# The forgetting stage scores up to three blocks ahead, and the page gates are set up in the projection

## The chip, the cores and the metric

The kernel runs on one core of one Trainium2 chip. The time is device microseconds (us) of the program from its start to its end, the median of several executions. Profile rows come from one execution of the same program, taken by the hardware profiler. Engines: PE multiplies matrices, DVE, ACT and POOL work on vectors, SP issues most of the DMA transfers. Each engine runs its own instructions in the order in which they are written, and waits at semaphores for the others.

## The reference

One decoder layer for two groups with shared weights: a prompt of 2048 tokens, and 8 samples that add one token each to a past of 4096 tokens, which lies in pages of 128. The layer projects the normed input to all mixers at once, runs three mixers (dilated windows, forgetting attention, Mamba-2), projects back, and applies a convolutional feed-forward part and a final norm. What this change touches is the forgetting attention (`fox`): 4 heads of 64, scores shifted by sums of log gates.

```python
def fox_prompt(q, k, v, logf):
    cum = jnp.cumsum(logf, axis=1).transpose(0, 2, 1)
    ...
        s = jnp.einsum('bqhe,bkhe->bhqk', qb, k) * SCALE
        s = s + cq[..., :, None] - cum[:, :, None, :]
        s = jnp.where(causal, s, NEG_INF)
        return jnp.einsum('bhqk,bkhe->bqhe', jax.nn.softmax(s, axis=-1), vf)

def fox_decode(q, k, v, logf, kv_pool, logf_pool, page_table):
    past = kv_pool[page_table]
    lf_past = logf_pool[page_table].reshape(b, S, H)
    suffix = lax.cumsum(lf_past, axis=1, reverse=True) - lf_past
    s_past = jnp.einsum('bthe,bshe->bhts', q, past[:, :, 0]) * SCALE
    s_past = s_past + suffix.transpose(0, 2, 1)[:, :, None, :] + cn[..., :, None]
    ...
```

The suffix sums of `lf_past` over each sample's 32 pages are what is called the page gates here (`rest`).

## The kernel before

The program is a row of stages; each ends before the next begins. `project` (0 to about 611 us of the profile) multiplies the normed input (17 tiles of 128 tokens, in two halves) with all columns, 14 blocks of columns in all (two rounds over the columns), in 119 steps. A step is one token tile with one block of columns: 24 matmuls, since each of 8 chunks is done as three products of values split into a high and a low part (`pj_w_hi`, `pj_w_lo`, `pj_h_hi`, `pj_h_lo`). ACT rounds the weights of the next block to the high part, DVE subtracts for the low part (L3364), chunk by chunk during the block before. SP brings weights (L3204) and stores each finished row block (L3214), and in between, near step 103, the inputs of the next stage: `fox.load` with the constants (L166), the first head's queries (L167), keys and values.

`fox_stage` (about 611 to 1017 us) does two things beside each other. Prompt: for each head, four blocks of 512 queries; block number b = 0 to 15 has 4, 8, 12, 16, then 16, 12, 8, 4 slots and so on (one slot a key tile of 128), 160 slots. In a slot, PE computes the scores twice: with queries as rows (`fp_s`, L901 to L904), of which DVE takes the maximum (L711) and ACT the sum of exponentials (L804), for the block that comes next; and with keys as rows (`fp_t`, L921 to L924) for the block at hand, of which ACT makes probabilities that PE multiplies with the values (L941). When the last maximum of a block is known, DVE writes `m_tok` (L717, L718), PE turns it (L956), and the block may begin. At places given by tables (`scores_at`, `parts_at`) the slots also turn parts of q and k (L882) from `q_tok` and `k_tok`, of which there is one buffer each, loaded by SP for the next head (L433, L430).

Samples: SP fetches pages of keys and values (L409), 4 pages a quarter, POOL multiplies with the query (L470), DVE sums, PE and ACT finish. Before that the page gates are set up: POOL gathers them (L458), PE transposes (L609), DVE copies and sums (L487 to L490), PE multiplies with triangles (L619, L621), DVE copies to `rest` (L497) and adds (L503, L508). These steps stand at slots 2 to 9. `SET_UP = 9` is the slot at which the rest of the set-up is done; SP fetches more than the first 28 pages only after it.

The order is written out by hand: each engine's program loops over blocks and slots, and a generator (`beside.until(slot)`) puts the samples' steps between. The last stage, `channel_mixer`, normalises y in groups and stores it; SP then stores `s_gate`, and a block of its own (`finish`) stores `p_edge`.

Of the kernel before, what the change touches and what calls it, by code (L numbers as in the profile page):

```python
# [20 lines left out]
P = 128  # L21
# [109 lines left out]
class FoxInputs:  # L131


    AUG, QB, H = 4, 512, B_HEADS

    def __init__(self, ctx, nc, consts):
# [3 lines left out]
        def sem(name):  # L140
# [13 lines left out]
        self.q_more = sb("q_more", [P, 3, self.QB], F32R)  # L154
        self.m_tok = sb("m_tok", [P, 2, 4, H, AUG], F32R)
        self.table = sb("table", [1, DEC * PAGES], I32)
        (self.consts_landed, self.q_landed, self.k_landed, self.v_landed, self.table_landed, self.lf_ready, self.cum_mm,
         self.aug_ready, self.fixed, self.patterned, self.zeroed) = (sem(n) for n in (
             "consts_landed", "q_landed", "k_landed", "v_landed", "table_landed", "lf_ready", "cum_mm",
             "aug_ready", "fixed", "patterned", "zeroed"))  # L160
# [11 lines left out]
    def fill(self, pool):  # L172
        for r in range(3):
            pool.memset(self.q_more[0:HD, r].bitcast(F32), 0.0).then_inc(self.zeroed, 1)

    def rates(self, v, gates):
# [9 lines left out]
        v.wait_ge(self.zeroed, 3)  # L186
        for r in range(3):
            v.tensor_copy(self.q_more[0:H * AUG, r], self.pattern[:, 0:1].to_broadcast([H * AUG, self.QB])
                          ).then_inc(self.fixed, 1)
# [23 lines left out]
def fox_stage(nc, area, load_next, inputs, pa, consts_d, gates, mb, index_d, kv_d, logf_pool_d, logf_s_d, lf_landed, logf_stored):  # L213
# [4 lines left out]
    QB = 512  # L218
    AUG = 4
# [11 lines left out]
    for b in range(NBLK - 1):  # L231
        within = {4: 4 if size[b + 1] == 8 else 3, 8: 7, 12: 10, 16: 14}[size[b]]
        for n in range(size[b + 1]):
            scores_at.setdefault((b, n * within // size[b + 1]), []).append(n)
# [7 lines left out]
    for b in range(NBLK - 2):  # L242
        parts_at[b, 1] = [("q", b + 2)]
# [25 lines left out]
    SET_UP = 9  # L269
# [4 lines left out]
    with ExitStack() as ctx:  # L274
# [6 lines left out]
        def sem(name):  # L281
# [8 lines left out]
        q_both = sb("q_both", [P, 3, QB], F32R)  # L290
# [3 lines left out]
        neg = sb("neg", [P, 2, 4, 4])  # L294
        den = sb("den", [P, 2, 4, 4])
        scale = sb("scale", [P, 2, 4, 4])
# [5 lines left out]
        index = sb("index", [P, 2], I32)  # L302
# [3 lines left out]
        q_own = sb("q_own", [P, DEC, F])  # L306
# [3 lines left out]
        rest = sb("rest", [P, DEC, H, PAGES])  # L310
# [14 lines left out]
        page_sum = sb("page_sum", [P, 2, H])  # L325
        spare = area[:]
        lf_row = spare[:, 0:1024].rearrange("p (k c) -> p k c", k=2)
        lfT = spare[:, 1024:2048].rearrange("p (k c) -> p k c", k=2)
        page_sum_b = spare[:, 2048:3072].rearrange("p (k h c) -> p k h c", k=2, h=H)
        k_own = spare[:, 4096:6144].rearrange("p (b f) -> p b f", b=DEC)  # L330
        out_dec = q_own[:, 0:2]
# [32 lines left out]
        top_turned, diag_ready, lf_turned, lfT_ready, sums_ready, rest_mm, rest_ready = (sem(n) for n in (  # L364
            "top_turned", "diag_ready", "lf_turned", "lfT_ready", "sums_ready", "rest_mm", "rest_ready"))
        own_mult, setup_done, rest_read = sem("own_mult"), sem("setup_done"), sem("rest_read")
# [21 lines left out]
        def _(sp):  # L388
# [3 lines left out]
            sp.dma_start(q_own[:], bcast(pa.tensor, BQ, [[COLS_A, DEC], [1, F]])).then_inc(own_landed, 16)  # L392
# [25 lines left out]

            for n in range(7):
                fetch(n)  # L420
            fetched = 7
            for b, (h, q) in enumerate(blocks):
                for i in range(size[b]):
# [3 lines left out]
                    for g in range(H - 1):  # L427
                        if (b, i - 1) == keys_done[g]:
                            sp.wait_ge(part_turned, part_no["k", g, 3])
                            sp.dma_start(k_tok[:], head(BK, g + 1)).then_inc(k_landed, 16)  # L430
                    if i == 2 and b % 4 == 1 and h + 1 < H:
                        sp.wait_ge(part_turned, part_no["q", b + 2])
                        sp.dma_start(q_tok[:], head(BQ, h + 1)).then_inc(q_landed, 16)  # L433
                        sp.wait_ge(valued, first_group[4 * h])
                        sp.dma_start(v_tok[:, (h + 1) % 2], head(BV, h + 1)).then_inc(v_landed, 16)
                    if slot == SET_UP + 1:
                        sp.wait_ge(setup_done, 1)
                    if slot == SLOTS // 2:
                        load_next(sp)
                    while slot > SET_UP and fetched < NQ and (  # L440
# [13 lines left out]
        def decode_pool(pool):  # L454
            pool.dma_start(index[:], index_d).then_inc(lf_landed, 16)
            pool.wait_ge(lf_landed, 16)
            for k in range(2):
                pool.indirect_dma_start(lf_row[:, k], None, logf_pool_d,  # L458
                                        bass.IndirectOffsetOnAxis(ap=index[:, k:k + 1], axis=0)).then_inc(lf_landed, 16)
            yield 2  # L460
            pool.wait_ge(own_landed, 16 * (4 + COLS))
            pool.tensor_tensor(k_own, q_own[:], k_own, ALU.mult).then_inc(own_mult, 1)

            def product(a, k):
                n = a * QUARTS + k
                pool.wait_ge(page_landed[n % RING], 16 * QUART * (n // RING + 1))
                if n >= 2:
                    pool.wait_ge(reduced, n - 1)
                for pair in (slice(0, 2), slice(2, 4)):
                    last = pool.tensor_tensor(prod[:, n % 2, pair], quarter(n)[:, pair, 0],  # L470
                                              q_own[:, a // 2:a // 2 + 1].to_broadcast([P, 2, F]), ALU.mult)
# [9 lines left out]
        def decode_vector(v):  # L481
            dve.link(v, v.memset(mask4[:], 0.0))
            v.sem_inc(mask_set, 1)
            for k in range(2):
                yield 3 + k
                v.wait_ge(lf_turned, k + 1)
                v.tensor_copy(lfT[:, k], e_ps[:]).then_inc(lfT_ready, 1)  # L487
            v.wait_ge(lf_landed, 48)
            dve.link(v, v.reduce_sum(page_sum[:], lf_row.rearrange("p k (n h) -> p k h n", h=H), AX.X))
            v.tensor_copy(page_sum_b, page_sum[:].unsqueeze(3).to_broadcast([P, 2, H, P])).then_inc(sums_ready, 1)  # L490
            yield 7
            v.wait_ge(own_landed, 16 * (4 + COLS))
            for k in range(2):
                if k:
                    yield 8
                v.wait_ge(rest_mm, k + 1)
                v.tensor_copy(rest[:, 4 * k:4 * k + 4].rearrange("p b h g -> p h b g"),  # L497
                              e_ps[:].rearrange("p (h b g) -> p h b g", h=H, g=PAGES)).then_inc(rest_read, 1)
            v.wait_ge(rest_read, 2)
            dve.link(v, v.memset(e_o, 0.0))  # L500
            v.sem_inc(rest_ready, 1)
            yield SET_UP
            dve.link(v, v.tensor_tensor(rest[:].rearrange("p b h g -> p (b h) g"),  # L503
# [96 lines left out]
        def decode_tensor(pe):  # L600
            yield 2
            pe.wait_ge(consts_landed, 16)
            pe.wait_ge(lf_landed, 48)
            for k in range(2):
                if k:
                    yield 4
                    pe.wait_ge(lfT_ready, 1)
                for h in range(H):
                    last = pe.transpose(e_ps[:, h * P:(h + 1) * P],  # L609
                                        lf_row[:, k].rearrange("p (n h) -> p h n", h=H)[:, h], ident)  # L610
                last.then_inc(lf_turned, 1)
            yield 6
            pe.wait_ge(lfT_ready, 2)
            pe.wait_ge(sums_ready, 1)
            for k in range(2):
                if k:
                    yield 8
                    pe.wait_ge(rest_read, 1)
                pe.matmul(e_ps[:], consts[:, TRI_GT], lfT[:, k], start=True, stop=False)  # L619
                for h in range(H):  # L620
                    last = pe.matmul(e_ps[:, h * P:(h + 1) * P], page_sum_b[:, k, h], consts[:, PAGE_AFTER],  # L621
                                     start=False, stop=(h == H - 1))
                last.then_inc(rest_mm, 1)

# [36 lines left out]
        def _(pool):  # L661
# [4 lines left out]
            for b in range(NBLK):  # L666
                for i in range(size[b]):
                    beside.until(first[b] + i)
                    if i == 2 and 3 <= b + 2 < NBLK:

                        pool.wait_ge(turned, first[b])
                        to = blocks[b + 2][0]
                        pool.tensor_copy(q_more[0:AUGS, (b + 2) % 3], pattern[:, to:to + 1].to_broadcast([AUGS, QB])
# [8 lines left out]
        def _(v):  # L682
            beside = Beside(decode_vector(v))

            def low(kind, *at):
# [4 lines left out]
                if kind == "q":  # L690
                    r = at[0] % 3
# [8 lines left out]
            def maximum(b, n):  # L700
                q, (j, k) = blocks[b][1], tiles_in[b][n]
                w = QB if k < q else (j + 1) * P
                if n == 0:

# [5 lines left out]
                v.wait_ge(scored, first[b] + n + 1)  # L710
                last = v.reduce_max(neg[:, b % 2, j, k:k + 1], s_ps[:, (first[b] + n) % 3, 0:w], AX.X, negate=True)  # L711
                last.then_inc(maxed, 1)
                if n == size[b] - 1:
                    v.wait_ge(maxed, first[b + 1])
                    dve.link(v, v.tensor_reduce(top[:, b % 2], neg[:, b % 2, :, 0:q + 1], AX.X, ALU.min))
                    h = blocks[b][0]
# [3 lines left out]
                    v.tensor_tensor(scale[:, b % 2, :, 0:q + 1], top[:, b % 2].unsqueeze(2).to_broadcast([P, 4, q + 1]),  # L720
                                    neg[:, b % 2, :, 0:q + 1], ALU.subtract).then_inc(scale_in, 1)

            def denominators(b):
# [3 lines left out]
                dve.link(v, v.tensor_tensor(scale[:, b % 2, :, 0:q + 1], scale[:, b % 2, :, 0:q + 1],  # L727
                                            den[:, b % 2, :, 0:q + 1], ALU.mult))
# [1794 lines left out]
def channel_mixer(nc, carried, h2_d, x2_d, w_up_d, w_down_d, small_d, final_w_d, edge, y_p_d, y_s_d, s_gate_d):  # L2523
# [12 lines left out]
    with ExitStack() as ctx:  # L2536
# [80 lines left out]
        def _(sp):  # L2617
# [102 lines left out]
            for m in range(YT, YT + second.yt):  # L2720
                store_y(m)
# [950 lines left out]
```

## Time and profile before

| | |
|---|---|
| median of 3 runs | 3110.17 us (3109.69 to 3111.78) |
| the profiled execution's own time | 3106.94 us |
| its span, first to last instruction | 3105.2 us |
| mean granted clock of PE | 0.977 |

The profile belongs to a run of 3106.94 us; what is worked out from its rows is a difference against that time and is then set on the median. L numbers are lines of the kernel before; lines of the changed kernel are named as such.

### The profile page before, as it was taken

Reading aid. Unit: us, or ns where it says so; the run is one execution under the profiler, and the core shown is the slowest. Engines: PE = TensorE matmul, PEld = TensorE weight load, DVE = VectorE, ACT = ScalarE, POOL = GpSimd, SP = SyncE. Lnnn points to the kernel's source line nnn. Section 1 sums busy time; section 2 is a strip of 40 time slices with the busy share of each in tenths; the row PEclk is TensorE's granted clock in tenths of the full one; section 3 lists DMA queues with packets and bytes.
Section 4 is the critical chain, followed back from the end, with each engine's and each line's share of the span. In section 5 each row is a group of like instructions: output and inputs, shape, how many; then the busy total and the mean of one; then the engine's idle time right before and its main releaser. Section 6 shows DMA issues by size and latency. Waiting matters only on the chain. (4 is left out here: it accounts for less than half of the span.)

```text
span 3105.2 us, 44498 instructions
## 1 busy us (share of the span) xinstructions
PE 2927.2 (94%) x15777; PEld 2464.5 (79%) x15777; DVE 1611.8 (52%) x3051; ACT 967.0 (31%) x2010; POOL 759.6 (24%) x570
## 2 busy tenths in 40 slices
PE   8999999979889899879979999999998999999997
PEld 5888889845455799768779999999996888888886
DVE  5113311268677788757555554455557444444445
ACT  4223321256565456533331111222113111111112
POOL 4001100035444355422202211112221111122210
PEclk9999999989899999989989999999999999999999
DMA  4555334567775443267551111111113411111101
GB/s 142 177 204 183 114 136 142 134 183 221 207 202 155 136 125 96 73 199 226 198 204 41 41 41 65 58 41 41 41 55 128 144 41 41 41 54 54 54 14 56
DMA packets 237238, 349.80 MB, mean 113 GB/s; under 512 B 75321, under 2 KB 172122, under 8 KB 231119
## 3 DMA queue, kind: packets, MB, share of 16 engines
q1 hardware_dynamic: 236151, 325.40, 33.5%
q0 software_dynamic: 944, 22.61, 2.0%
q8 instruction: 75, 1.23, 0.2%
q14 instruction: 68, 0.56, 0.1%
HBM read 283.14 MB, written 93.97 MB: 121 GB/s over the span
## 5 line engine op out<-in xcount | busy, mean ns | idle before, releaser
L2746 POOL TENSOR_TENSOR cm_dn_lo<-cm_dn_raw,cm_dn_hi 128x1024 fp32r<-128x1024 f32 x44 | 108.3, 2482 | 975.5 <-ACT cm_dn_hi L2795 975.5
L3483 PE MATMUL pj_acc<-pj_w_hi,pj_h_hi 128*128 128x480 f32 (+3 forms) x896 | 334.5, 373 | 0.9 <-DVE pj_h_lo L3358 0.9
L3484 PE MATMUL pj_acc<-pj_w_lo,pj_h_hi 128*128 128x480 f32 (+3 forms) x896 | 332.9, 372 | 0.0
L3485 PE MATMUL pj_acc<-pj_w_hi,pj_h_lo 128*128 128x480 f32 (+3 forms) x896 | 332.7, 371 | 0.0
L3039 PE MATMUL cm_g_ps<-cm_h_hi,cm_up_hi 128*128 128x344 f32 (+1 forms) x880 | 310.5, 353 | 11.2 <-DVE cm_h_lo L2851 10.9
L3041 PE MATMUL cm_g_ps<-cm_h_hi,cm_up_lo 128*128 128x344 f32 (+1 forms) x880 | 309.1, 351 | 0.0
L3039 PE MATMUL cm_u_ps<-cm_h_hi,cm_up_hi 128*128 128x344 f32 (+1 forms) x880 | 308.3, 350 | 0.0
L3040 PE MATMUL cm_g_ps<-cm_h_lo,cm_up_hi 128*128 128x344 f32 (+1 forms) x880 | 308.3, 350 | 0.0
L3041 PE MATMUL cm_u_ps<-cm_h_hi,cm_up_lo 128*128 128x344 f32 (+1 forms) x880 | 308.1, 350 | 0.0
L3040 PE MATMUL cm_u_ps<-cm_h_lo,cm_up_hi 128*128 128x344 f32 (+1 forms) x880 | 307.2, 349 | 0.0
L3364 DVE TENSOR_TENSOR pj_w_lo<-area,pj_w_hi 128x480 fp32r<-128x480 f32 (+3 forms) x112 | 75.6, 697 | 381.8 <-ACT pj_w_hi L3320 381.8
L2739 POOL TENSOR_TENSOR cm_up_lo<-area,cm_up_hi 128x2048 fp32r<-128x2048 f32 x42 | 195.4, 4654 | 176.7 <-ACT cm_up_hi L2771 176.7
L2874 DVE TENSOR_SCALAR area<-area 128x344 f32<-128x344 f32 (+2 forms) x110 | 54.2, 493 | 331.4 <-ACT area L2788 189.7
L2784 ACT ACTIVATE area<-cm_g_ps 128x344 f32<-128x344 f32 (+1 forms) x110 | 55.1, 511 | 511.2 <-PE cm_g_ps L3041 511.0
L3039 PEld LDWEIGHTS cm_g_ps<-cm_h_hi,cm_up_hi 128*128 128x128 f32 x880 | 166.3, 189 | 36.1 <-issue 21.0
L3483 PEld LDWEIGHTS pj_acc<-pj_w_hi,pj_h_hi 128*128 128x128 f32 x896 | 169.6, 189 | 23.1 <-issue 3.9
L3484 PEld LDWEIGHTS pj_acc<-pj_w_lo,pj_h_hi 128*128 128x128 f32 x896 | 169.3, 189 | 17.6
L3485 PEld LDWEIGHTS pj_acc<-pj_w_hi,pj_h_lo 128*128 128x128 f32 x896 | 169.2, 189 | 17.5
L3297 ACT ACTIVATE area<-pj_acc,area 128x480 f32<-128x480 f32 (+6 forms) x119 | 76.1, 640 | 339.8 <-PE pj_acc L3485 262.4
L3040 PEld LDWEIGHTS cm_g_ps<-cm_h_lo,cm_up_hi 128*128 128x128 f32 x880 | 166.4, 189 | 15.9
L3041 PEld LDWEIGHTS cm_g_ps<-cm_h_hi,cm_up_lo 128*128 128x128 f32 x880 | 166.4, 189 | 15.8
L3041 PEld LDWEIGHTS cm_u_ps<-cm_h_hi,cm_up_lo 128*128 128x128 f32 x880 | 165.5, 188 | 15.9
(460 smaller groups left out, 6526.7 us busy)
## 6 DMA issues: line engine op xcount, KB each, us to landing
area<-in_w_up SPq DMA_DIRECT2D x44, 1024.0 KB, 6.6
fp_kv_low<-in_fox_kv SPq DMA_DIRECT2D x168, 256.0 KB, 3.0
area<-in_fox_kv SPq DMA_DIRECT2D x88, 256.0 KB, 2.9
cm_dn_raw<-in_w_down SPq DMA_DIRECT2D x44, 512.0 KB, 3.6
out_s_win<-in_cache POOLq DMA_DIRECT2D x8, 2047.0 KB, 8.6
proj_a<-area SPq DMA_DIRECT2D x48, 240.0 KB
sp_raw<-proj_b SPq DMA_DIRECT2D x16, 640.0 KB, 4.0
area<-in_w_a SPq DMA_DIRECT2D x10, 960.0 KB, 6.9
```

The source lines that it names most:

```text
L2739: pool.tensor_tensor(up_lo[:, s], up_raw[:, s], up_hi[:, s].bitcast(F32), ALU.subtract).then_inc(up_ready, 1)
L2746: pool.tensor_tensor(dn_lo[:, s], dn_raw[:, s], dn_hi[:, s].bitcast(F32), ALU.subtract).then_inc(dn_ready, 1)
L2784: act.activation(gate[:, s, HALO + at[b]:HALO + at[b + 1]], g_ps[:, b, 0:H.widths[b]], ACT.Copy).then_inc(gate_ready, 1)
L2874: dve.link(v, v.tensor_scalar(conv[:, 0:ws], gate[:, s, at[b]:at[b] + ws], taps[0], tap_b, ALU.mult, ALU.add))
L3039: pe.matmul(out, hi, h_hi[:, k, cs], start=(k == 0), stop=False)
L3040: pe.matmul(out, hi, h_lo[:, k, cs], start=False, stop=False)
L3041: last = pe.matmul(out, lo, h_hi[:, k, cs], start=False, stop=(k == KT - 1))
L3297: act.activation(row[0:m, n % ROWS, 0:wide], acc[0:m, n % BANKS, 0:wide], ACT.Copy, scale=rstd[0:m, t:t + 1]).then_inc(evac, 1)
L3364: v.tensor_tensor(w_lo[:, j % 2, k, 0:n], w_raw[:, k, 0:n], w_hi[:, j % 2, k, 0:n].bitcast(F32), ALU.subtract).then_inc(w_ready, 1)
L3483: pe.matmul(out, h_hi[:, k, place(t)], w_hi[:, j % 2, k, 0:wide], start=(k == 0), stop=False)
L3484: pe.matmul(out, h_hi[:, k, place(t)], w_lo[:, j % 2, k, 0:wide], start=False, stop=False)
L3485: last = pe.matmul(out, h_lo[:, k, place(t)], w_hi[:, j % 2, k, 0:wide], start=False, stop=(k == KT - 1))
```

## The change

Four things are changed.

1. Scores of a block may stand up to three blocks ahead of it. `q_both` and `q_more` have four buffers (`QS`) instead of three, `neg`, `den` and `scale` four instead of two. A rule sets the slot of each score backwards from block 11 to block 5; only what stands in blocks 6 to 11 moves. In scores a slot, blocks 6 to 10: before `[1,1,0,1,0,1,0,0]`, `[2,1,1,0]`, `[2,2,2,2]`, `[2,2,2,1,2,2,1,0]`, `[2,2,1,2,1,2,2,1,2,1,0,0]`; now `[1,1,1,1,1,1,1,2]`, `[1,1,2,1]`, `[1,2,1,1]`, `[2,1,1,2,1,1,2,1]`, `[1,2,1,1,2,1,2,1,2,1,0,0]`.
2. The parts of q stand a block earlier for this, so the next head's queries are loaded at slot 3 of a head's first block (before: slot 2 of its second) and turned at slot 1 of its second block (before: of its third).
3. The page gates' gathers, transposes, sums and triangles are done in `project`, behind steps 104 to 107, in the bank `pj_sum`; `SET_UP` is 5. The sample's queries `q_own` are loaded one by one into two buffers, beside one load of all for the own key. The gates' temporaries move to `area`.
4. At the end the y norms are done in two groups instead of three, `p_edge` and `s_gate` are stored ahead of y, and the block `finish` is gone.

```diff
@@ class FoxInputs
+    def pages_tensor(self, pe, landed):
+        H, consts = self.H, self.consts
+        pe.wait_ge(self.consts_landed, 16)
+        pe.wait_ge(landed, 48)
+        for k in range(2):
+            if k:
+                yield
+                pe.wait_ge(self.lfT_ready, 1)
+            for h in range(H):
+                last = pe.transpose(self.bank[:, h * P:(h + 1) * P],
+                                    self.lf_row[:, k].rearrange("p (n h) -> p h n", h=H)[:, h], consts[:, IDENT])
+            last.then_inc(self.lf_turned, 1)
+        yield
+        pe.wait_ge(self.lfT_ready, 2)
+        pe.wait_ge(self.page_sums_ready, 1)
+        for k in range(2):
+            if k:
+                yield
+                pe.wait_ge(self.rest_read, 1)
+            pe.matmul(self.bank, consts[:, TRI_GT], self.lfT[:, k], start=True, stop=False)
+            for h in range(H):
+                last = pe.matmul(self.bank[:, h * P:(h + 1) * P], self.page_sum_b[:, k, h], consts[:, PAGE_AFTER],
+                                 start=False, stop=(h == H - 1))
+            last.then_inc(self.rest_mm, 1)
+
+    def pages_vector(self, v, dve, landed):
+        H = self.H
+        for k in range(2):
+            if k:
+                yield
+            v.wait_ge(self.lf_turned, k + 1)
+            v.tensor_copy(self.lfT[:, k], self.bank).then_inc(self.lfT_ready, 1)
+            if k == 0:
+                v.wait_ge(landed, 48)
+                dve.link(v, v.reduce_sum(self.page_sum[:], self.lf_row.rearrange("p k (n h) -> p k h n", h=H), AX.X))
+                v.tensor_copy(self.page_sum_b, self.page_sum[:].unsqueeze(3).to_broadcast([P, 2, H, P])
+                              ).then_inc(self.page_sums_ready, 1)
+        for k in range(2):
+            yield
+            v.wait_ge(self.rest_mm, k + 1)
+            v.tensor_copy(self.rest[:, 4 * k:4 * k + 4].rearrange("p b h g -> p h b g"),
+                          self.bank.rearrange("p (h b g) -> p h b g", h=H, g=PAGES)).then_inc(self.rest_read, 1)
@@ fox_stage
-    for b in range(NBLK - 2):
-        parts_at[b, 1] = [("q", b + 2)]
+    parts_at[0, 1], parts_at[0, 2] = [("q", 2)], [("q", 3)]
+    for b in range(1, NBLK - QS + 1):
+        parts_at[b, 1] = [("q", b + QS - 1)]
@@ SP
+            load_q(0), load_q(1)
             for n in range(7):
                 fetch(n)
...
+                    if i == 3 and b % 4 == 0 and h + 1 < H:
+                        sp.wait_ge(part_turned, part_no["q", b + 3])
+                        sp.dma_start(q_tok[:], head(BQ, h + 1)).then_inc(q_landed, 16)
                     if i == 2 and b % 4 == 1 and h + 1 < H:
-                        sp.wait_ge(part_turned, part_no["q", b + 2])
-                        sp.dma_start(q_tok[:], head(BQ, h + 1)).then_inc(q_landed, 16)
@@ project, DVE's loop over the steps
+                if n == page_step + 2:
+                    v.wait_ge(squared, ALL_TILES)
+                    v.wait_ge(summed, ALL_TILES)
+                if n >= page_step + 2:
+                    next(paging, None)
@@ project, PE's loop over the steps (page_step is 103)
+                if n == page_step + 1:
+                    pe.wait_ge(mean_ready, ALL_TILES)
+                if n >= page_step + 1:
+                    next(paging, None)
@@ channel_mixer
-        norms = ([(0, YT)], [(0, 4), (4, 6), (6, 8)])
+        norms = ([(0, YT)], [(0, 4), (4, 8)])
```

DVE's program, last third of the projection. Before, the low parts of the last two blocks' weights (428 columns, 8 chunks each) stand in a row, then the gates' arithmetic:

```order
L3364 TENSOR_TENSOR pj_w_lo<-area,pj_w_hi 128x430 x8
L3364 TENSOR_TENSOR pj_w_lo<-area,pj_w_hi 128x428 x16
L3392 TENSOR_TENSOR area<-area,pj_bias 128x170
L3393 TENSOR_SCALAR area<-area 128x17x4
L3394 TENSOR_SCALAR pj_mag<-area 128x170
```

DVE's program of the changed kernel at the same place (L224 copies the transposed gates out of the bank, L233 the finished ones):

```order
L3412 TENSOR_TENSOR pj_w_lo<-area,pj_w_hi 128x428 x9
L224 COPY pj_sq<-pj_sum 128x512
L227 TENSOR_REDUCE fp_page_sum<-pj_hs 128x8
L228 COPY area<-fp_page_sum 128x1024
L3412 TENSOR_TENSOR pj_w_lo<-area,pj_w_hi 128x428 x2
L224 COPY pj_sq<-pj_sum 128x512
L3412 TENSOR_TENSOR pj_w_lo<-area,pj_w_hi 128x428
L233 COPY fp_rest<-pj_sum 128x4x4x32
L3412 TENSOR_TENSOR pj_w_lo<-area,pj_w_hi 128x428 x2
L233 COPY fp_rest<-pj_sum 128x4x4x32
L3412 TENSOR_TENSOR pj_w_lo<-area,pj_w_hi 128x428 x2
```

The first copy now stands behind nine of the sixteen chunks: the eight of the last block but one and the first of the last.

PE's program of the changed kernel between two steps of the projection, behind step 105 and behind step 106, where before one step followed the other directly:

```order
L3543 MATMUL pj_acc<-pj_w_hi,pj_h_lo 128x428
L202 MATMUL pj_sum<-sp_consts,pj_hs 128x128 x4
L3541 MATMUL pj_acc<-pj_w_hi,pj_h_hi 128x428
...
L3543 MATMUL pj_acc<-pj_w_hi,pj_h_lo 128x428
L212 MATMUL pj_sum<-pj_sq,sp_consts 128x512
L214 MATMUL pj_sum<-sp_consts,area 128x128 x4
L3541 MATMUL pj_acc<-pj_w_hi,pj_h_hi 128x428
```

The four transposes (L202) and the five matmuls (L212, L214) now stand in the row of the projection's matmuls, once more each at the neighbouring steps.

SP's program, where the 28 page fetches of the forgetting stage end. Before (`fp_q_tok` is the next head's queries, `mix_b<-fp_o_tok` the store of a block):

```order
L408 ISA x2
L409 ISA
L409 DMA fp_kv_low<-in_fox_kv 128x512
L433 DMA fp_q_tok<-proj_a 128x16x64
L435 DMA fp_v_tok<-proj_a 128x16x64
L417 DMA mix_b<-fp_o_tok 128x4x64
L430 DMA fp_k_tok<-proj_a 128x16x64
L408 TENSOR_LOAD fp_table
```

And in the changed kernel, the two loads ahead of the first fetch and the end of the 28:

```order
L465 DMA fp_q_own<-proj_a 128x256 x2
L483 TENSOR_LOAD fp_table
...
L484 DMA fp_kv_low<-in_fox_kv 128x512
L509 DMA fp_q_tok<-proj_a 128x16x64
L512 DMA fp_v_tok<-proj_a 128x16x64
L483 TENSOR_LOAD fp_table
L483 ISA x2
L484 ISA
L484 DMA area<-in_fox_kv 128x512
```

The queries' load still follows the 28 fetches; the part that needs it stands a block earlier in PE's program, and the store and the keys' load now follow the next 16 fetches.

## Rows read from the trace of the kernel before

**Rows 1.** The page, busy time, share and instructions by engine

```profile
PE 2927.2 (94%) x15777; PEld 2464.5 (79%) x15777; DVE 1611.8 (52%) x3051; ACT 967.0 (31%) x2010; POOL 759.6 (24%) x570
```

**Rows 2.** Stretches: length, busy time (instructions) by engine, PEclk, DMA share, GB/s

```profile
420.00:611.00 191.00, 188.20 (x926) 173.55 (x924) 30.41 (x79) 40.27 (x72) 0.00 (x0) 1.00 0.42 126
802.00:905.00 103.00, 84.77 (x526) 51.67 (x526) 73.95 (x165) 63.31 (x168) 44.68 (x39) 0.93 0.69 192
```

**Rows 3.** One projection step and the stretches around one PE stall, PE alone

```profile
542.30:547.00 4.70, 4.70 (x25) 1.00 1.02 315
...
663.30:671.50 8.20, 0.00 (x0) 0.56 0.39 104
671.50:674.90 3.40, 3.36 (x13) 0.56 0.71 242
```

**Rows 4.** ACT's timeline, projection: start, duration, operation [idle before, its end]

```profile
532.98 0.62 ACT L3297 ACTIVATE area<-pj_acc,area 128x430 f32<-128x430 f32 x1 [4.07 <-PE pj_acc L3485]
...
557.11 0.56 ACT L3320 ACTIVATE pj_w_hi<-area 128x428 fp32r<-128x428 f32 x1 [9.25 <-DMA area<-in_w_b]
```

**Rows 5.** DVE's timeline, same stretch

```profile
557.70 0.60 DVE L3364 TENSOR_TENSOR pj_w_lo<-area,pj_w_hi 128x428 fp32r<-128x428 f32 x1 [32.41 <-ACT pj_w_hi L3320]
```

**Rows 6.** The load of the constants: line, then issue to landing

```profile
L166 SPq DMA_DIRECT2D sp_consts<-in_consts x1: 918/918/918, 535.3 to 535.3; - x1
...
DMA to landing us min/median/max: 12.8/12.8/12.8
```

**Rows 7.** PE's timeline, start of the fox stage

```profile
639.97 0.75 PE L609 MATMUL fp_e<-sp_consts,area 128*128 128x128 f32 x4
644.48 0.60 PE L882 MATMUL fp_z<-sp_consts,fp_q_tok 128*64 128x128 f32 x4
645.94 1.10 PE L619 MATMUL fp_e<-area,sp_consts 128*128 128x512 f32 x2 [0.85 <-DVE area L490]
647.68 0.48 PE L901 MATMUL fp_s<-fp_k_both,fp_q_both 128*128 128x512 f32 x1
671.54 1.01 PE L956 MATMUL fp_z<-sp_consts,fp_m_tok 128*16 128x128 f32 x4 [8.28 <-DVE fp_m_tok L718]
```

**Rows 8.** DVE's timeline, same stretch

```profile
628.71 2.58 DVE L727 TENSOR_TENSOR fp_scale<-fp_scale,fp_den 128x4 f32<-128x4 f32 x1
639.23 0.69 DVE L487 COPY area<-fp_e 128x512 f32<-128x512 f32 x1
643.09 1.97 DVE L489 TENSOR_REDUCE fp_page_sum<-area 128x8 f32<-128x1024 f32 x1
662.39 1.23 DVE L503 TENSOR_TENSOR fp_rest<-fp_rest,fp_logf 128x1024 f32<-128x1024 f32 x1
663.65 2.29 DVE L508 TENSOR_REDUCE fp_s_own<-area 128x32 f32<-128x2048 f32 x1
```

**Rows 9.** SP's timeline there: the DMA issues in their order

```profile
617.47 30.49 SPq L409 DMA_DIRECT2D fp_kv_low<-in_fox_kv  x28
648.01 0.43 SPq L433 DMA_DIRECT2D fp_q_tok<-proj_a  x1
```

**Rows 10.** The load of the next head's queries: issue to landing

```profile
DMA to landing us min/median/max: 4.5/4.9/5.1
```

**Rows 11.** POOL's timeline, start of the fox stage

```profile
628.78 2.49 POOL L470 TENSOR_TENSOR fp_prod<-fp_kv_low,fp_q_own 128x512 f32<-128x512 f32 x2
```

**Rows 12.** PE's waits by what ended them, 802 to 905 us

```profile
PE fp_s L901 <- ACT fp_s L804: 7.7, 9, 1.8
```

**Rows 13.** DVE's timeline, end of the program

```profile
3095.99 0.16 DVE L2946 TENSOR_SCALAR cm_sq<-cm_sq 128x2 f32<-128x2 f32 x1
3097.47 2.48 DVE L2952 SCALAR_TENSOR_TENSOR cm_y<-cm_y,cm_rstd,area 128x1024 f32<-128x1024 f32 x2
```

**Rows 14.** SP's timeline, end of the program

```profile
3103.31 0.33 SPq L3504 DMA_DIRECT2D out_p_edge<-edge  x1
```

**Rows 15.** The last stores of y: issue to landing

```profile
DMA to landing us min/median/max: 2.6/2.6/2.8
```

More of the change, by code:

```diff
@@ L230, in fox_stage @@
     scores_at = {}
[L231 to L234, printed above, removed]
+    ahead = [(b, n) for b in range(1, NBLK) for n in range(size[b])]
+    place = [(b, i) for b in range(NBLK) for i in range(size[b])]
+    wanted = {}
+    for b in range(1, NBLK):
+        within = {4: 4 if size[b] == 8 else 3, 8: 7, 12: 10, 16: 14}[size[b - 1]]
+        for n in range(size[b]):
+            wanted[b, n] = first[b - 1] + n * within // size[b]
+    at = first[12] - 2
+    for b in range(11, 4, -1):
+        earliest = first[b - 3] + 6 if size[b - 3] > 6 else first[b - 2]
+        for n in range(size[b] - 1, -1, -1):
+            limit = first[b] - 2 if n == size[b] - 1 else at
+            at = min(at - (0.75 if b >= 8 else 1), limit)
+            wanted[b, n] = max(min(int(at), wanted[b, n]), earliest)
+    for b, n in ahead:
+        scores_at.setdefault(place[wanted[b, n]], []).append((b, n))
+    assert sorted(wanted.values()) == [wanted[k] for k in ahead]
     keys_at = {(0, 3): (0, 2), (1, 5): (0, 3),
@@ L268, in fox_stage @@
     COLS = 4
-    SET_UP = 9
+    SET_UP = 5
     def part_slot(a, step):
@@ L439, in _ @@
                         load_next(sp)
+                    for s in range(2, DEC):
+                        if slot == part_slot(2 * s - 3, 9):
+                            sp.wait_ge(multiplied, (2 * s - 2) * QUARTS)
+                            load_q(s)
                     while slot > SET_UP and fetched < NQ and (
@@ L600, in decode_tensor @@
         def decode_tensor(pe):
[L601 to L623, printed above, removed]
             def attend(a, k):
@@ L789, in shift @@
                 act.wait_ge(m_turned, b + 1)
[L790 removed]
+                act.activation(q_more[0:AUGS, b % QS], z_ps[0:AUGS], ACT.Copy).then_inc(m_rows, 1)
             def exp(b, i):
@@ L900, in score @@
                 ts, ks = slice(j * P, (j + 1) * P), slice(k * QB, k * QB + w)
-                pe.matmul(out, q_both[:, b % 3, ts], k_both[:, x, ks], start=True, stop=False)
-                last = pe.matmul(out, q_more[:, b % 3, ts], k_more[:, x, ks], start=False, stop=(k < q))
+                pe.matmul(out, q_both[:, b % QS, ts], k_both[:, x, ks], start=True, stop=False)
+                last = pe.matmul(out, q_more[:, b % QS, ts], k_more[:, x, ks], start=False, stop=(k < q))
                 if k == q:
@@ L920, in score_turned @@
                 ks = slice(i * P, (i + 1) * P)
-                pe.matmul(out, k_both[:, x, ks], q_both[:, b % 3, lo:QB], start=True, stop=False)
-                last = pe.matmul(out, k_more[:, x, ks], q_more[:, b % 3, lo:QB], start=False, stop=(diag < 0))
+                pe.matmul(out, k_both[:, x, ks], q_both[:, b % QS, lo:QB], start=True, stop=False)
+                last = pe.matmul(out, k_more[:, x, ks], q_more[:, b % QS, lo:QB], start=False, stop=(diag < 0))
                 if diag >= 0:
```

214 lines of the change are left out of this document (107 added, 107 removed).

## Prediction, made before the changed kernel ran

> **What bounds the kernel now.** I read the page first: of a span of 3105.2 us TensorE (PE) is busy 94% [rows 1]. So a change matters where it makes PE wait or spares it a wait, and not by how busy another engine is. The second view is the table of stretches. From 420 to 611 us, the tail of the projection, PE is busy 188.2 of 191 us at a granted clock of 1.00 [rows 2], and its single step of 4.70 us is busy throughout [rows 3]: there is no idle time there in which new PE work or a new wait could hide. From 802 to 905 us, blocks 6 to 11 of the forgetting stage, PE is busy 84.8 of 103 us at a clock of 0.93 [rows 2]: 18.2 us of gaps that a better order could fill. Then the timelines of PE, DVE, ACT and SP at the places that the change touches. The reader is to see two things in them: SP's queue is slow at both places where the change asks for something earlier, and DVE works in program order, so that an operation placed behind a waiting one waits as well.
>
> **The page gates' set-up in the projection.** The changed program puts the first four transposes behind step 104, the next four behind step 105, and two sets of five matmuls behind steps 106 and 107. Where do these steps lie? ACT drains step 102 at 532.98 us, when it ends [rows 4]; at 4.70 us a step [rows 3], step 104 ends at about 542.3, step 105 at 547.0.
>
> The first transposes need the constants (`consts_landed`). Their load is issued by SP at 535.3 us and lands 12.8 us later [rows 6], at 548.05. PE would wait there 5.7 us.
>
> The second transposes need DVE's copy of the first (`lfT_ready`). DVE has that copy behind the ninth `pj_w_lo` of 428 columns, which is the first chunk of the last weight block. This chunk runs at 557.70, after 32.41 us of DVE idle; it waited for ACT, and ACT (557.11) for the weights' DMA [rows 4, 5]. Nothing in the edit moves that DMA: it hangs on SP's queue, and SP waits for nothing of PE's set-up. The chunk ends at 558.3, the copy out of PSUM takes 0.69 (the one of L487 [rows 8]), so PE goes on at about 559.05. Step 105 would have ended at 547.0: 12.05 us lost. The wait for the constants lies inside this, since 548.05 plus transposes and a step is 553.2, before 559.05; the second wait decides. PE's in-order queue holds 13 more steps behind it, and ACT, DVE and SP wait for those: nothing is given back at the end, as PE is the bound up to 608.
>
> To this comes the set-up's own work. Four transposes (L609) show 0.75 us with an overlapped end [rows 7], and the next matmul starts some 0.5 after them; the first four lie inside the wait, the second four count 0.5. A set of five matmuls is the stretch from 645.94 to 647.68, 1.74 us [rows 7], twice 3.5. DVE's sum of the pages (1.97 for L489 [rows 8]) and the copies behind it end at about 563.6, before PE asks for them at 564.2, so no third wait. The clock: the long stall of before, 8.28 us [rows 7], was followed by 3.4 us at a granted clock of 0.56 [rows 3], most of it at 1.2 instead of 2.4 GHz; that loses 1.5 us of work. The stall in the projection gets the same 1.5, between 0 and 3. Sum: 12.05 + 0.5 + 3.5 + 1.5 = **+17.5 us**, 16 to 19. POOL's gathers go out long before, behind POOL's last copy, where POOL is idle (no POOL work from 420 to 611 [rows 2]); they cost nothing. Were there no waits, the price would be 2 x 0.5 + 3.5 = 4.5.
>
> **The start of the forgetting stage.** Taken out: the transposes and page matmuls, 2 x 0.5 + 2 x 1.74, with waits of 0.2 to 1.1 before them, together some 6.5 us of PE. Brought forward: PE turns part q of block 4, the next head's first, at slot (1,1) instead of (2,1). In time (1,1) is 644.48, where PE turned the part of block 3 [rows 7]. But its data come from SP's load of `q_tok`, and SP issues 28 page fetches first, from 617.47 for 30.49 us [rows 9]. The change leaves it behind them and adds two small loads in front, so about 648.8 is the earliest; landing takes 4.5 to 5.1 us [rows 10]: about 654. PE would reach (1,1) near 643 and stand for some 10 us, and the following scores, exponentials and maxima with it. Before, 26.9 us passed from (1,1) to the moment (671.4) when block 2's maximum lets PE go on [rows 7]. From the late part on, the same work without the second half of the page work (two sets of matmuls and the waits at them, 5.4 us) is 21.5 us: 654 + 21.5 = 675.5, **+4 us** against 671.4. The bounds: that 8.28 us stall was DVE's set-up (L503, L508 [rows 8] and what follows them) in front of the last maximum; with SET_UP at slot 5 it can run beside PE's wait, which gives up to 6 us back (-2); if nothing is caught up, the 10 us count in full (+10).
>
> Here one rule of the Trainium skill speaks against the change and can be weighed. A DVE operation of four columns (L727) took 2.58 us from 628.71, and POOL's two products ran from 628.78 for 2.49 [rows 8, 11]; so small an operation takes 0.16 elsewhere [rows 13]. "SBUF — State Buffer", section "Who interferes with whom", says that DVE and GpSimd share one pair of ports as an exclusive lock, so that a DVE operation with two SBUF inputs, or a cast, can be blocked for the whole of a GpSimd instruction. By the rule POOL's products, which set-up at slot 5 lets out earlier, could hold the cast before `m_ready` once more, 2.5 us, and my sum would be 3126.5. I leave this out of the sum, since before had such a collision as well.
>
> **Blocks 6 to 11.** The scores are spread as one or two a slot from block 6 on, and a fourth buffer of `q_both` and `q_more` carries them. No matmul is added or removed. Of PE's gaps there 7.7 us are waits of a score for ACT's exponential of the score three before (nine times) [rows 12]; these are what bunched scores make, so half of them, **-4 us**, is my value. Bounds: all of them and the half-clock stretches that they cause, -11 (3.4 us of the 7 us that a clock of 0.93 costs in 103 us [rows 2]); on the other side +3, if the last head's queries, which SP again brings for (9,1), come late.
>
> **The end.** DVE finishes y in three groups before, in two after; a group's chain of six small operations is 3095.99 to 3097.47, 1.48 us [rows 13], all on the path, since DVE runs it in front of the last products, which end at 3099.95. So the last y is ready at 3098.5. Before, its store was followed by two more transfers, the last (`out_p_edge`) issued at 3103.31 only after the others had landed [rows 14]; now these go first, early. A y store lands 2.6 us after its issue [rows 15]: 3101.1; with 0.4 to 0.8 us for issue and end the span closes at 3101.5 to 3101.9 instead of 3105.2: **-3.5 us** (-2.5 to -4.3, by whether a landing or the end takes half a us more or less).
>
> Costed at nothing: six of the `q_own` loads, which lie among SP's page fetches of later blocks (uncovered some 0.4 us each, as `q_tok`'s issue takes [rows 9], 2.4 together); the gates' temporaries in the area (the same operations); the two `m_tok` memsets of a head's first two blocks, now directly ahead of the last maximum's result, while PE has matmuls of the block before (at 0.16 each [rows 13], eight blocks, 2.6 if nothing covers them).
>
> **Sum.** 17.5 + 4 - 4 - 3.5 = +14 us. The profiled execution took 3106.94, so 3121; the median of the runs is 3110.17, 3.2 above it, which puts the changed kernel's median at **3124 us**. What a measurement of this kernel can tell from no change is about 0.2%, 6.2 us.
>
> **Rivals.**
> *The waits don't come.* If the copy at DVE got its turn before the ninth chunk, or that chunk's weights came 12 us earlier, the projection would cost 4.5 in place of 17.5: +1, 3111 us, no change. For it: the order of loads against PE can shift. Against it: the weights' DMA stands in SP's queue behind the constants, and rows 4 and 5 show it late with PE running freely. 10%.
> *SP's queue runs ahead (the other side).* SP's place decides both stalls. If it stood 10 us earlier at both, the constants and weights would land before PE and DVE ask and `q_tok` before (1,1): the projection at 4.5, and the stage's start at -10 (page work 6.5 and about half of the 8.28 us stall gone). 4.5 - 10 - 4 - 3.5 = -13: 3097 us. It decides from about 8 us on. Against it: nothing is taken out of SP's queue ahead of these places. 10%.
> *The queries' wait counts in full.* If the stage's start is +10, the sum is +20: 3130 us. For it: PE, ACT and DVE all stand in order behind that part. 10%.
>
> **How the numbers follow.** The forecast has 70%; at its low end (16 - 2 - 11 - 4.3 = -1.3) it is no change any more, for which I take 6 of the 70. Slower: 64 + 10 = 74%; same: 10 + 6 = 16%; faster: 10%. The range reaches from the first rival, 3110, to the third, 3131, and leaves out the faster case and extremes, under 2 in 10; the forecast's own, with one term at a time at its bound, is 3117 to 3131.
>
> **What would show it.** PE's timeline in the projection: two gaps near 542 and 553 us, ended by the constants' DMA and by DVE's copy L224, and the stage starting some 16 to 18 us later. In the stage: a PE gap at the third part q (L920), released by the DMA of `fp_q_tok`, and no long stall before L956 of block 2. In blocks 6 to 11: fewer waits for ACT. At the end: y's stores last. I am wrong if the second gap is missing (first rival), or if the queries land before PE asks.

## The result: 0.55% slower, and the profile after

The changed kernel took 3129.2 us (median of 4 runs, 3127.84 to 3133.72) against 3110.98 for the kernel before, measured beside it (4 runs): a ratio of 1.0055, 95% interval 1.0043 to 1.0067. That is 18 us more by the medians; the forecast was 14 more, 3124, in a range of 3110 to 3131. The span of the profiled execution grew from 3105.2 to 3126.9 us. These two executions took 3106.94 and 3128.93 us; the first lies 4.0 below the median of its kernel, so that some 3.8 of the 22 us between them come from which executions were profiled, and a row of the next table that differs by 1 or 2 us says little.

Where the 21.7 us of the span came from can be read at landmarks on PE, each stretch of after against the same one of before:

| stretch, by PE's first matmul in it | before | after | difference | forecast |
|---|---|---|---|---|
| start to forgetting stage | 611.55 | 629.36 | +17.8 | +17.5 |
| stage's start to block 2 | 64.37 | 70.87 | +6.5 | +4 |
| blocks 2 to 5 | 126.42 | 127.37 | +0.9 | 0 |
| blocks 6 to 11 | 133.35 | 134.59 | +1.2 | -4 |
| block 12 to the next stage | 84.63 | 82.40 | -2.2 | 0 |
| from there to PE's last matmul | 2068.73 | 2069.47 | +0.7 | 0 |
| end | 16.11 | 12.84 | -3.3 | -3.5 |

**The projection.** The timeline of PE shows where the page gates' transposes stand and what ended the idle time before them:

```profile
548.06 1.10 PE L202 MATMUL pj_sum<-sp_consts,pj_hs 128*128 128x128 f32 x4 [4.93 <-issue]
559.17 1.13 PE L202 MATMUL pj_sum<-sp_consts,pj_hs 128*128 128x128 f32 x4 [3.92 <-DVE pj_sq L224]
...
565.82 1.02 PE L212 MATMUL pj_sum<-pj_sq,sp_consts 128*128 128x512 f32 x2
566.68 1.05 PE L214 MATMUL pj_sum<-sp_consts,area 128*128 128x128 f32 x8
```

Both waits are there, in place of a stretch that was gapless before [rows 3]. The first bears the name "issue", which is time for which the profile shows no releaser; it ends at 548.06, and the constants' load shows when they landed, 12.3 us after an issue at 535.6, which is 547.9. The gates themselves, the other load that the transposes need, were issued by POOL at 413.6 and 415.0 and landed at most 8.4 us later, so they are not what PE waited for:

```profile
L171 SPq DMA_DIRECT2D sp_consts<-in_consts x1: 572/572/572, 535.6 to 535.6; - x1
...
DMA to landing us min/median/max: 12.3/12.3/12.3
```

DVE's timeline at the second wait (start, duration, operation, idle before and what ended it):

```profile
557.91 0.60 DVE L3412 TENSOR_TENSOR pj_w_lo<-area,pj_w_hi 128x428 fp32r<-128x428 f32 x1 [31.77 <-ACT pj_w_hi L3368]
558.43 0.68 DVE L224 COPY pj_sq<-pj_sum 128x512 f32<-128x512 f32 x1
```

This is what answers to [rows 5]: the copy L224 starts where the ninth chunk ends, and PE goes on at 559.17. The transposed gates had been ready since about 549; the copy stood nine us behind a chunk of weights that it has nothing to do with. What the two waits do to the clock is in PE's stretches (length, busy time and instructions, PEclk, DMA share, GB/s):

```profile
543.00:548.10 5.10, 0.17 (x2) 0.73 1.02 327
548.10:555.25 7.15, 7.15 (x28) 0.71 1.11 230
555.25:559.20 3.95, 0.04 (x2) 0.98 1.00 321
559.20:566.00 6.80, 6.80 (x29) 0.76 0.72 200
```

After each wait PE works part of the next step at 1.2 instead of 2.4 GHz: 0.29 of 7.15 and 0.24 of 6.80 us are lost, 3.7 together. The 17.8 us are then 8.85 of waiting, 3.7 of clock, some 4.5 of moved work (an estimate: what is left; the experiments give 4) and 0.8 that PE was already late at step 102 in this execution (ACT drained it at 533.82, before at 532.98 [rows 4]).

**The start of the stage.** PE's timeline, from the part that needs the next head's queries to block 2:

```profile
629.36 0.60 PE L920 MATMUL fp_z<-sp_consts,fp_q_tok 128*64 128x128 f32 x4 [3.38 <-PEq L3171]
...
673.42 1.03 PE L920 MATMUL fp_z<-sp_consts,fp_q_tok 128*64 128x128 f32 x4 [10.47 <-DMA fp_q_tok<-proj_a]
695.68 1.01 PE L994 MATMUL fp_z<-sp_consts,fp_m_tok 128*16 128x128 f32 x4 [3.14 <-DVE fp_m_tok L756]
700.23 0.39 PE L959 MATMUL fp_t<-fp_q_both,fp_k_both 128*128 128x512 f32 x1
```

and SP's issues beside it:

```profile
635.53 31.48 SPq L484 DMA_DIRECT2D fp_kv_low<-in_fox_kv  x28
667.05 0.43 SPq L509 DMA_DIRECT2D fp_q_tok<-proj_a  x1
```

The 8.28 us before L956 [rows 7] have become 3.14 before L994, and a stall of 10.47 us has come up that the kernel before did not have: the queries, issued behind the 28 fetches and landing some 6 us later.

**Blocks 6 to 11.** PE's waits there by what ended them (total, times, longest), and the stretch itself; waits for ACT's exponentials of scores (L939) went down, but waits for its probabilities (L979) came up, and the clock fell:

```profile
PE fp_s L939 <- ACT fp_s L842: 4.8, 7, 1.3
PE fp_e L691 <- DVE fp_o_part L633: 3.7, 3, 1.7
PE fp_o L979 <- ACT fp_probs L836: 3.0, 3, 1.8
```

```profile
827.60:962.19 134.59, 116.39 (x682) 0.91 0.73 205
```

The same blocks of the kernel before, their waits for the exponentials and for the probabilities, and the stretch:

```profile
PE fp_s L901 <- ACT fp_s L804: 8.3, 10, 1.8
...
PE fp_o L941 <- ACT fp_probs L798: 0.2, 1, 0.2
```

```profile
802.34:935.69 133.35, 112.41 (x682) 0.95 0.71 199
```

The same 682 matmuls are 4.0 us longer busy at a clock of 0.91 than at 0.95, while the idle time fell from 20.9 to 18.2 us.

**The end.** DVE's last products and SP's issue of the last stores:

```profile
3117.23 0.17 DVE L2989 TENSOR_SCALAR cm_sq<-cm_sq 128x4 f32<-128x4 f32 x1
...
3118.74 4.87 DVE L2995 SCALAR_TENSOR_TENSOR cm_y<-cm_y,cm_rstd,area 128x1024 f32<-128x1024 f32 x4
```

```profile
3110.25 13.72 SPq L2694 DMA_DIRECT2D out_y_p<-cm_y  x8
```

One chain of small operations instead of two, and nothing behind y's stores [rows 13, 14].

### The profile page after: what moved, and what is told of

The parts are those of the page before. It is cut to its first block and busy times, and to the rows that moved or that the text cites. A ratio compares the mean times of both kernels' runs of the same rounds, so it can differ in the third digit from the quotient of the medians.

```text
span 3126.9 us, 44488 instructions
## 1 busy us (share of the span) xinstructions
PE 2940.2 (94%) x15777; PEld 2473.6 (79%) x15777; DVE 1608.4 (51%) x3046; ACT 967.8 (31%) x2009; POOL 758.6 (24%) x570
## 5 line engine op out<-in xcount | busy, mean ns | idle before, releaser
L3079 PEld LDWEIGHTS cm_g_ps<-cm_h_hi,cm_up_hi 128*128 128x128 f32 x880 | 166.0, 189 | 36.8 <-issue 21.7
```

Of the source, the lines that this page charges most:

```text
L3079: pe.matmul(out, hi, h_hi[:, k, cs], start=(k == 0), stop=False)
```

## The experiments

The theory: the loss is two waits on loads that SP issues late (the constants and, through DVE's program order, the last weights in the projection; the queries in the stage), and the moved work itself. The rivals: the moved work, or the bank, costs the time; the stage's start is bound by DVE and POOL, so that the queries' wait only shows what would be lost elsewhere; the spread scores lengthen the stage. Ratios are to the kernel before, in runs beside each other; 0.001 is 3.1 us.

**Page gates eight steps later.**

```diff
-    page_step = begins[2 * NB - 2]
+    page_step = begins[2 * NB - 1]
```

> The page gates' set-up stands eight steps later, behind steps 112 to 115, where the constants have long landed and all low parts of the weights are made. Theory of the waits (PE loses the time at the constants and at DVE's copy behind the ninth chunk): both gaps of 4.9 and 3.9 us go, and the half clock after them; the forgetting stage starts some 5 us later than before instead of 17.8, and the kernel is about 13 us faster than the changed kernel, near 3116 us. Rival (the moved matmuls themselves, or their bank, cost the time): the start stays 15 us or more late and the time within 3 us of 3129.

Measured: 3115.73 us, ratio 1.0009 (0.9998 to 1.0019); the changed kernel had 1.0055, so 14 us came back. PE's timeline has no idle time before any of the four pieces, and the stage starts at 615.62, 4.1 us later than before:

```profile
579.24 0.63 PE L202 MATMUL pj_sum<-sp_consts,pj_hs 128*128 128x128 f32 x4
584.37 0.63 PE L202 MATMUL pj_sum<-sp_consts,pj_hs 128*128 128x128 f32 x4
589.50 1.02 PE L212 MATMUL pj_sum<-pj_sq,sp_consts 128*128 128x512 f32 x2
...
615.62 0.61 PE L920 MATMUL fp_z<-sp_consts,fp_q_tok 128*64 128x128 f32 x2 [3.38 <-PEq L3171]
...
659.04 0.39 PE L920 MATMUL fp_z<-sp_consts,fp_q_tok 128*64 128x128 f32 x1 [8.63 <-DMA fp_q_tok<-proj_a]
```

The place decides, not the work: moved work without waits costs some 4 us, where the sum had 4.5 for it. The queries' wait is still there.

**DVE's copy ahead of the chunks.** In DVE's loop the call of the page gates' piece is moved ahead of the chunks of the same step:

```diff
+                if n >= page_step + 2:
+                    next(paging, None)
                 if n < N and block_of(n) + 1 < 2 * NB:
                     for k in chunks_at.get(steps[n][2], ()):
                         split(block_of(n) + 1, k)
...
-                if n >= page_step + 2:
-                    next(paging, None)
```

> Only DVE's order is changed: in each step its piece of the page gates' set-up stands ahead of the chunks of weights, not behind them. If DVE's order decides the second wait, the gap of 3.9 us before the second transposes goes, the wait for the constants of 4.9 us stays, and the third piece waits a little for the ninth chunk: some 4 to 6 us faster than the changed kernel, 3123 to 3125 us. If the wait for the constants alone sets the loss, the gap moves behind the first one and the time stays at 3129.

Measured: 3121.05 us, ratio 1.0029 (1.0017 to 1.0041), 8 us less than the changed kernel, more than the 4 to 6 expected. DVE copies at 549.10, before the chunk:

```profile
549.10 0.69 DVE L224 COPY pj_sq<-pj_sum 128x512 f32<-128x512 f32 x1 [23.97 <-PE pj_sum L202]
...
557.73 0.60 DVE L3412 TENSOR_TENSOR pj_w_lo<-area,pj_w_hi 128x428 fp32r<-128x428 f32 x1 [5.32 <-ACT pj_w_hi L3368]
```

and PE keeps the first wait only (here the constants landed 12.7 us after an issue at 535.1, which is 547.8):

```profile
547.87 1.10 PE L202 MATMUL pj_sum<-sp_consts,pj_hs 128*128 128x128 f32 x4 [5.74 <-issue]
554.40 0.63 PE L202 MATMUL pj_sum<-sp_consts,pj_hs 128*128 128x128 f32 x4
559.54 1.02 PE L212 MATMUL pj_sum<-pj_sq,sp_consts 128*128 128x512 f32 x2
```

The stage starts at 623.07, 6.3 us earlier than in the changed kernel: mainly the second wait of 3.9 and the 1.6 lost to the clock behind it. DVE's program order is a cause of its own. The wait for the constants is the other; that rests on its end at their landing in both kernels, as no run moves their load alone.

**The queries behind 16 fetches.** SP's loop over the first fetches:

```diff
             for n in range(7):
+                if n == 4:
+                    sp.wait_ge(part_turned, part_no["q", 3])
+                    sp.dma_start(q_tok[:], head(BQ, 1)).then_inc(q_landed, 16)
                 fetch(n)
...
-                    if i == 3 and b % 4 == 0 and h + 1 < H:
+                    if i == 3 and b % 4 == 0 and 0 < h and h + 1 < H:
```

> SP loads the next head's queries behind 16 of the 28 page fetches instead of behind all of them; nothing else moves. Theory of the late queries: PE's gap of 10.5 us before the third part q goes, the second block of the stage is 6 to 12 us shorter, and the time 3117 to 3123 us. Rival (the block is bound by DVE's set-up or by POOL's products, and the gap only shows up elsewhere): the stall moves to the wait before the next block's maximum and the time stays within 3 us of 3129.

Measured: 3120.66 us, ratio 1.0025 (1.0013 to 1.0036), 9 us less than the changed kernel. SP issues the queries at 654.41:

```profile
635.50 18.87 SPq L484 DMA_DIRECT2D fp_kv_low<-in_fox_kv  x16
654.41 0.44 SPq L498 DMA_DIRECT2D fp_q_tok<-proj_a  x1
655.60 13.43 SPq L484 DMA_DIRECT2D fp_kv_low<-in_fox_kv  x12
```

PE turns the part without a gap; the waits between 642 and 694 us are those that were there beside the long one in the changed kernel, and only the waits for ACT grew, from 6.1 to 8.4 us:

```profile
663.93 1.06 PE L923 MATMUL fp_z<-sp_consts,fp_q_tok 128*64 128x128 f32 x4
```

```profile
PE fp_s L942 <- ACT fp_s L845: 8.4, 7, 2.5
PE fp_z L997 <- DVE fp_m_tok L759: 3.1, 1, 3.1
```

The wait before the next maximum stays at 3.1 us (3.14 in the changed kernel), so the stall did not move there. The stage's second block shrank from 40.88 to 33.54 us, by 7.3: the rival falls.

**The scores where they stood.** The loop that sets the slots backwards is left out:

```diff
-    at = first[12] - 2
-    for b in range(11, 4, -1):
...
-            wanted[b, n] = max(min(int(at), wanted[b, n]), earliest)
```

> The scores of blocks 6 to 11 stand again where they stood before the change; buffers, parts and all else are as in the changed kernel. If spreading the scores gains the 2.8 us of waits that the profile shows and costs as much or more in granted clock, the time is 3126 to 3132, no difference that can be told. If the spread itself is what makes these blocks 1.3 us longer than forecast, it is 2 to 5 us faster; if the spread pays and something else lengthens the blocks, 4 us or more slower.

Measured: 3130.9 us, ratio 1.0060 (1.0044 to 1.0075), 1.6 us over the changed kernel by the ratios and within their intervals. The blocks 6 to 11 took, with the scores as before (PE busy, PEclk as above):

```profile
826.34:962.08 135.74, 114.10 (x683) 0.94 0.72 208
```

So the spread isn't what made these blocks longer than in the kernel before; nor does it gain what was forecast. Against this run the changed kernel's blocks are idle 3.4 us less (18.2 against 21.6) and busy 2.3 us longer, at a clock of 0.91 against 0.94: waits gained and clock paid, as the first expectation has it.

**Late gates and early queries together.** Both edits from above.

> Page gates behind steps 112 to 115 and the next head's queries loaded behind 16 page fetches, together. If the two waits are the whole loss and independent of each other, their gains add: about 13 and 7 us less than the changed kernel, within 3 us of the kernel before (ratio to it 0.998 to 1.001), with the stage starting 4 us late and block 2 some 3 us late. If one wait hid the other, less than 15 us of the 18 come back (ratio 1.001 or more). If the moved set-up really frees the start of the stage, as the change intends, block 2 starts on time or early and the ratio is 0.997 or less.

Measured: 3108.53 us (12 runs), ratio 0.9979 (0.9967 to 0.9991): 6.5 us less than the kernel before. The ratio lies just below the first expectation's range (0.998 and more) and above the third's (0.997 and less); block 2 begins early, as in the third. The stage starts at 615.97, 4.4 us late; its start takes 58.30 us instead of 64.37, so block 2 begins 1.7 us early:

```profile
801.06:934.06 133.00, 115.13 (x682) 0.92 0.73 207
615.97:674.27 58.30, 40.65 (x195) 0.83 0.83 234
```

The two gains, 14 and 9 us when tried alone, add to more than the loss of 17. With both waits gone, the stage's start is 6.1 us shorter for the 4.4 that the moved set-up costs in the projection; how much of the 6.1 is the set-up's and how much the early queries', these runs don't separate.

**All three.** The scores put back as well.

> As the kernel with late gates and early queries, with the scores of blocks 6 to 11 where they stood before. If the spread is worth nothing, the two differ by less than 3 us; if spread scores gain, this one is 4 us or more slower, if they cost clock, 2 to 4 us faster.

Measured: 3109.92 us, ratio 0.9981 (0.9970 to 0.9993); 1.4 us over the one with spread scores, no difference that can be told. Its blocks 6 to 11, again with more idle time (21.8 against 17.9 us) and a higher clock than with spread scores:

```profile
805.03:940.93 135.90, 114.11 (x682) 0.94 0.72 203
```

**The end alone**, on the kernel before.

```diff
-        norms = ([(0, YT)], [(0, 4), (4, 6), (6, 8)])
+        norms = ([(0, YT)], [(0, 4), (4, 8)])
...
+            sp.dma_start(p_edge_d, edge[:]).then_inc(gates_stored, 16)
+            sp.dma_start(s_gate_d, s_gate).then_inc(gates_stored, 16)
             for m in range(YT, YT + second.yt):
                 store_y(m)
-            sp.dma_start(s_gate_d, s_gate).then_inc(gates_stored, 16)
```

> The kernel before with the change of the program's end alone: two groups of norms, the last rows and gates stored ahead of y, the last block gone. By the sum of the prediction 3.5 us less than before (2.5 to 4.3), ratio 0.9989, with all stages up to the end as before. Rival (the end only looks shorter because the transfers wait for something else, such as the copies that run beside the program): the time stays.

Measured: 3111.46 us, ratio 0.9996 (0.9984 to 1.0007). The interval holds both 0.9989 and 1: the runs can't tell. The profile can for the end itself: from PE's last matmul to the end of the span 12.85 us (3093.20 to 3106.05), before 16.11:

```profile
3096.37 0.17 DVE L2951 TENSOR_SCALAR cm_sq<-cm_sq 128x4 f32<-128x4 f32 x1
...
3097.88 4.87 DVE L2957 SCALAR_TENSOR_TENSOR cm_y<-cm_y,cm_rstd,area 128x1024 f32<-128x1024 f32 x4
```

In the same profile its blocks 6 to 11, whose code is that of the kernel before, took 135.71 us at a clock of 0.94, not 133.35 at 0.95:

```profile
803.91:939.62 135.71, 114.00 (x683) 0.94 0.69 200
```

## Why the prediction was right, and where it wasn't

**The projection (+17.5, measured +17.8): right, though pieces inside its first term were off.** That term ran from the undisturbed end of step 105 (547.0) to the end of the second wait: 12.05 us forecast, 12.17 measured (559.17). The place of both waits, their releasers and the end of the second came out, because that end hangs on the weights' DMA and not on what PE does. The step between the waits ran at low clock too and took 7.15 us, where I had some 5.2; that, and the 0.8 us by which PE was late, only ate into the second wait, which was 3.92 instead of some 5.9. What comes behind 559.17, moved work and clock, is 5.6 us against 5.5, the clock's part 1.6 against 1.5. The late place and DVE's order, each tried alone, take out what the theory said.

**The start of the stage (+4, measured +6.5): right mechanism, size too small.** The wait was 10.47 us, "some 10" in the forecast. What was too favourable was the rest: the work from the late part to block 2's maximum took 22.3 us (673.42 to 695.68), where I had 21.5; the queries landed 44.1 us after the stage's start, where 654 against 611.55 makes 42.5; and the clock over the second block was 0.68 (0.85 before). The queries alone, loaded earlier, bring the whole of it back (63.8 us from the stage's start to block 2, before 64.4).

**Blocks 6 to 11 (-4, measured +1.2 in the pair of profiles): this step failed.** "Half of the waits for ACT" was the term, and it counted waits that go as time gained. Those waits did about halve, from 8.3 to 4.8 us, but 3.0 us of waits for ACT's probabilities (L979) came up, and PE's matmuls took longer at a lower clock. The favourable bound, -11, even had the clock rise with the waits gone. The nine profiles at hand fall into two groups by the places of the scores, whatever else differs:

| blocks 6 to 11 | length | PE busy | PE idle | PEclk |
|---|---|---|---|---|
| places as before (kernel before, scores put back, all three, end alone) | 133.35 to 135.90 | 112.41 to 114.11 | 20.9 to 21.8 | 0.94 to 0.95 |
| spread (changed kernel, late gates, copy first, early queries, late gates with early queries) | 132.97 to 134.60 | 114.61 to 116.39 | 17.9 to 20.0 | 0.91 to 0.92 |

In the mean the spread takes away 2.8 us of idle time and adds 1.5 of busy time, so that 1.3 are left of the 4 (135.2 against 133.9). The groups don't overlap in idle time, busy time and clock, and two pairs that differ in the places alone (changed kernel and scores put back; late gates with early queries and all three) show the same: the lower clock goes with the spread. What in the spread order makes PE's clock fall stays open. In length the groups do overlap, and the two pairs of timed kernels (1.0060 against 1.0055, 0.9981 against 0.9979) show nothing: a gain of 1.3 us is too small for them.

**The end (-3.5, measured -3.3): right**, by the profiles of the changed kernel and of the end alone; in time it was too small to be told.

**The rule on the shared ports.** The prediction weighed one new collision of DVE's cast with POOL's products at 2.5 us and left it out of the sum. The changed kernel has a collision at block 1's last maximum, where a cast of four columns takes 2.19 us and ends 0.04 us after POOL's products do:

```profile
654.13 2.19 DVE L755 CAST fp_m_tok<-fp_top 128x4 fp32r<-128x4 f32 x1
```

```profile
653.80 2.48 POOL L548 TENSOR_TENSOR fp_prod<-fp_kv_low,fp_q_own 128x512 f32<-128x512 f32 x2
```

"SBUF — State Buffer" of the Trainium skill, section "Who interferes with whom", has DVE and GpSimd (POOL) lock the ports that they share, and these rows agree with it. But the kernel before had the same collision at the same maximum, with its end 0.03 us after POOL's:

```profile
635.44 2.76 DVE L717 CAST fp_m_tok<-fp_top 128x4 fp32r<-128x4 f32 x1
```

```profile
635.69 2.48 POOL L470 TENSOR_TENSOR fp_prod<-fp_kv_low,fp_q_own 128x512 f32<-128x512 f32 x2
```

So nothing was added there, as the sum supposed.

**The rivals.** That the waits don't come, and that SP's queue runs ahead, are excluded by the two gaps; the queries' wait counted nearly as the sum had it, 6.5 and not 10. What was wrong by a small amount in each direction (start of the stage +2.5, blocks 6 to 11 +5.2, blocks 2 to 5 and 12 to 15 together -1.3, later stages +0.7, projection and end together +0.5) makes the difference of 7.7 us between the span's 21.7 and the forecast 14. Between the medians' 18.2 and 14 it is 4; the rest is the choice of the profiled executions. The two larger misses went the same way, so they didn't cancel: 3129.2 lies near the upper end of the range.

## What to carry to other kernels

When work is moved into a gapless stretch, look first at what its inputs wait for at the new place, and at what stands in program order ahead of each of its helpers: here the same instructions cost 18 us at one place and 4 us eight steps later. A load that is wanted earlier has to be moved ahead in its queue as well, past every transfer that it doesn't need; the part that consumes it and the issue that feeds it are one edit. And put a wait's price at the moment at which its releaser comes, not at the sum of the pieces before it: that end was right to 0.1 us while the step in front of the wait ended 2 us later than forecast. And waits that an order takes away are not yet time gained: look at the granted clock and at the other waits over the same matmuls.

## What the runs showed that was not expected

A wait of 4 to 5 us in a gapless stretch cost some 2 us more than its length, as the next step ran partly at 1.2 GHz (0.71 over 7.15 us, 0.76 over 6.80). Spreading the scores took away idle time and lowered the clock of the same matmuls, from 0.94 or 0.95 to 0.91 or 0.92. The version with late gates and early queries has the lowest ratio of all that were run, 0.9979 (0.9967 to 0.9991), and beats both kernels; the one with the scores put back, 0.9981, can't be told from it.
